# Loads of the first microseconds moved between queues, spare matmuls ahead of them, and the output stored by whole row blocks, in a two-layer encoder on one core

### What does this kernel compute?

```python
for l in range(DEPTH):                      # DEPTH = 2
    h = rmsnorm(x, norm_mix[l])
    proj = h @ w_in[l]                      # 1024 -> 1952 columns
    da_q, da_k, da_v, c_q, c_kv, k_rope = jnp.split(proj, IN_SPLITS, axis=-1)
    # rotary embedding of da_q and da_k by positions; lam from the four lambda vectors
    o_da = diff_attention(da_q, da_k, da_v, lam)
    o_da = rmsnorm(o_da, da_subln[l], SUBLN_EPS) * (1.0 - lambda_init)
    q = rmsnorm(c_q, mla_q_norm[l]) @ mla_w_uq[l]       # 256 -> 384
    kv = rmsnorm(c_kv, mla_kv_norm[l]) @ mla_w_ukv[l]   # 128 -> 768
    o_ml = softmax_attention(q, k, v_ml, MLA_QK_DIM ** -0.5)
    x = x + jnp.concatenate([o_da, o_ml], axis=-1) @ w_out[l]
    h = rmsnorm(x, norm_ffn[l])
    if l % 2 == 0:
        x = x + swiglu(h, ffn_w_gate[l // 2], ffn_w_up[l // 2], ffn_w_down[l // 2])
    else:
        x = x + moe_swiglu(h, moe_router[l // 2], moe_w_gate[l // 2], moe_w_up[l // 2], moe_w_down[l // 2])
return rmsnorm(x, norm_final)
```

### What was edited?

x is issued first, both halves by SyncE; the gain rows are issued by ScalarE. Positions, frequencies, lambda vectors and the small rows of layer 0 are issued by GpSimd after the first half of x has landed. The small rows get semaphores of their own, and small_loaded counts only w_uq and w_ukv. TensorE makes six matmuls whose result nobody reads before it turns the gain rows. At the end the two row sums and the two reciprocals are computed together, ahead of the scaling, and each row block is stored in one transfer when both of its halves are done.

```diff
             def load_rows(l):
-                sp.dma_start(latent_gain[:, 0:Q_RANK], ...).then_inc(small_loaded, 16)
-                sp.dma_start(latent_gain[:, Q_RANK:], ...).then_inc(small_loaded, 16)
-                sp.dma_start(sub_gain[:, :], ...).then_inc(small_loaded, 16)
-
-            def load_start():
-                sp.dma_start(pos_i[:, :], ...).then_inc(rope_in, 16)
-                sp.dma_start(freq[:, :], freqs.to_broadcast([P, FREQS])).then_inc(rope_in, 16)
-                for i, vec in enumerate((lq1, lk1, lq2, lk2)):
-                    sp.dma_start(lam_vecs[:, i, :, :], ...).then_inc(lam_in, 16)
+                sp.dma_start(latent_gain[:, 0:Q_RANK], ...).then_inc(rows_loaded, 16)
+                sp.dma_start(latent_gain[:, Q_RANK:], ...).then_inc(rows_loaded, 16)
+                sp.dma_start(sub_gain[:, :], ...).then_inc(rows_loaded, 16)
...
-                    if l == 0 and n == 1:
-                        load_start()
-                        load_rows(0)
                     if l == 0 and n == 2:
                         load_small(0)
...
-            sp.dma_start(x[:, 0, :], x_v[:, 0, :]).then_inc(x_loaded[0], 16)
-            for i, norm_w in enumerate((norm_mix, norm_ffn)):
-                sp.dma_start(gain_rows[...], ...).then_inc(gain_rows_loaded, 16)
+            for t in range(TOKS):
+                sp.dma_start(x[:, t, :], x_v[:, t, :]).then_inc(x_loaded[t], 16)
...
             for t in range(TOKS):
-                for half, done in enumerate((left_done, right_done)):
-                    part = slice(half * 512, (half + 1) * 512)
-                    sp.wait_ge(done, t + 1)
-                    sp.dma_start(out_v[:, t, part], h[:, t, part]).then_inc(out_stored, 16)
-            sp.wait_ge(out_stored, 16 * 2 * TOKS)
+                sp.wait_ge(left_done, t + 1)
+                sp.wait_ge(right_done, t + 1)
+                sp.dma_start(out_v[:, t, :], h[:, t, :]).then_inc(out_stored, 16)
+            sp.wait_ge(out_stored, 16 * TOKS)
...
+            pool.wait_ge(x_loaded[0], 16)
+            pool.dma_start(pos_i[:, :], ...).then_inc(rope_in, 16)
+            pool.dma_start(freq[:, :], freqs.to_broadcast([P, FREQS])).then_inc(rope_in, 16)
+            for i, vec in enumerate((lq1, lk1, lq2, lk2)):
+                pool.dma_start(lam_vecs[:, i, :, :], ...).then_inc(lam_in, 16)
+            pool.dma_start(latent_gain[:, 0:Q_RANK], ...).then_inc(first_rows, 16)
+            pool.dma_start(latent_gain[:, Q_RANK:], ...).then_inc(first_rows, 16)
+            pool.dma_start(sub_gain[:, :], da_subln[0:1].to_broadcast([P, DA_V])).then_inc(first_rows, 16)
...
-            sc.dma_start(x[:, 1, :], x_v[:, 1, :]).then_inc(x_loaded[1], 16)
+            for i, norm_w in enumerate((norm_mix, norm_ffn)):
+                sc.dma_start(gain_rows[...], ...).then_inc(gain_rows_loaded, 16)
...
                 for t in range(TOKS):
                     sc.wait_ge(row_summed, t + 1)
                     sc.activation(norm_sd[:, t:t + 1], mean_sq[:, t:t + 1], ACT.Sqrt, ...).then_inc(row_sd, 1)
+                for t in range(TOKS):
                     sc.wait_ge(row_r, t + 1)
                     sc.wait_ge(half_gained, t + 1)
...
-                ve.wait_ge(small_loaded, 80 * (l + 1))
+                ve.wait_ge((first_rows, rows_loaded)[l], 48)
...
-                def right(t):
+                def inverse(t):
 
                     ve.wait_ge(row_sd, t + 1)
                     ve.reciprocal(norm_r[:, t:t + 1], norm_sd[:, t:t + 1]).then_inc(row_r, 1)
+
+                def right(t):
+
                     ve.wait_ge(row_r, t + 1)
...
                 sum_row(0)
                 gain_left(0)
+                sum_row(1)
                 gain_left(1)
-                sum_row(1)
+                inverse(0)
+                inverse(1)
                 right(0)
                 right(1)
...
-                pe.wait_ge(small_loaded, 80 * (l + 1))
+                pe.wait_ge(small_loaded, 32 * (l + 1))
...
+            def keep_running(n):
+
+                for _ in range(n):
+                    pe.matmul(bank[7][:, 0:P], ident[:, :], before[:, :], start=True, stop=True)
+
             pe.wait_ge(consts, CONSTS)
+            keep_running(6)
             pe.wait_ge(gain_rows_loaded, 16 * 2)
```

More of the change, by code:

```diff
@@ L337, in encoder @@
         small_loaded, router_loaded = sem("small_loaded"), sem("router_loaded")
+        first_rows, rows_loaded = sem("first_rows"), sem("rows_loaded")
         out_stored = sem("out_stored")
@@ L424, in load_rows @@
             def load_rows(l):
-                sp.dma_start(latent_gain[:, 0:Q_RANK], mla_q_norm[l:l + 1].to_broadcast([P, Q_RANK])).then_inc(small_loaded, 16)
-                sp.dma_start(latent_gain[:, Q_RANK:], mla_kv_norm[l:l + 1].to_broadcast([P, KV_RANK])).then_inc(small_loaded, 16)
-                sp.dma_start(sub_gain[:, :], da_subln[l:l + 1].to_broadcast([P, DA_V])).then_inc(small_loaded, 16)
-            def load_start():
-                sp.dma_start(pos_i[:, :], positions.rearrange("o (t p) -> p (o t)", p=P),
-                             allow_slow_non_contiguous=True).then_inc(rope_in, 16)
-                sp.dma_start(freq[:, :], freqs.to_broadcast([P, FREQS])).then_inc(rope_in, 16)
-                for i, vec in enumerate((lq1, lk1, lq2, lk2)):
-                    sp.dma_start(lam_vecs[:, i, :, :], vec.unsqueeze(0).to_broadcast([P, DEPTH, DA_DIM])).then_inc(lam_in, 16)
+                sp.dma_start(latent_gain[:, 0:Q_RANK], mla_q_norm[l:l + 1].to_broadcast([P, Q_RANK])).then_inc(rows_loaded, 16)
+                sp.dma_start(latent_gain[:, Q_RANK:], mla_kv_norm[l:l + 1].to_broadcast([P, KV_RANK])).then_inc(rows_loaded, 16)
+                sp.dma_start(sub_gain[:, :], da_subln[l:l + 1].to_broadcast([P, DA_V])).then_inc(rows_loaded, 16)
             def load_first():
@@ L462, in attention @@
                     load(place, 4 + n, w_out_v[l, :, :, n * FB:(n + 1) * FB])
-            sp.dma_start(x[:, 0, :], x_v[:, 0, :]).then_inc(x_loaded[0], 16)
-            for i, norm_w in enumerate((norm_mix, norm_ffn)):
-                sp.dma_start(gain_rows[i * DEPTH * KC:(i + 1) * DEPTH * KC, :],
-                             norm_w.rearrange("l (c p) -> (l c) p", p=P)).then_inc(gain_rows_loaded, 16)
+            for t in range(TOKS):
+                sp.dma_start(x[:, t, :], x_v[:, t, :]).then_inc(x_loaded[t], 16)
             attention(0)
@@ L557, in _ @@
                       allow_small_or_imprecise_dtypes=True).then_inc(consts, 1)
+            pool.wait_ge(x_loaded[0], 16)
+            pool.dma_start(pos_i[:, :], positions.rearrange("o (t p) -> p (o t)", p=P),
+                           allow_slow_non_contiguous=True).then_inc(rope_in, 16)
+            pool.dma_start(freq[:, :], freqs.to_broadcast([P, FREQS])).then_inc(rope_in, 16)
+            for i, vec in enumerate((lq1, lk1, lq2, lk2)):
+                pool.dma_start(lam_vecs[:, i, :, :], vec.unsqueeze(0).to_broadcast([P, DEPTH, DA_DIM])).then_inc(lam_in, 16)
+            pool.dma_start(latent_gain[:, 0:Q_RANK], mla_q_norm[0:1].to_broadcast([P, Q_RANK])).then_inc(first_rows, 16)
+            pool.dma_start(latent_gain[:, Q_RANK:], mla_kv_norm[0:1].to_broadcast([P, KV_RANK])).then_inc(first_rows, 16)
+            pool.dma_start(sub_gain[:, :], da_subln[0:1].to_broadcast([P, DA_V])).then_inc(first_rows, 16)
         CONSTS = 7
@@ L720, in act_hi @@
                                   ACT.Copy).then_inc(aT_hi_ready, 1)
-            sc.dma_start(x[:, 1, :], x_v[:, 1, :]).then_inc(x_loaded[1], 16)
+            for i, norm_w in enumerate((norm_mix, norm_ffn)):
+                sc.dma_start(gain_rows[i * DEPTH * KC:(i + 1) * DEPTH * KC, :],
+                             norm_w.rearrange("l (c p) -> (l c) p", p=P)).then_inc(gain_rows_loaded, 16)
             sc.wait_ge(consts, CONSTS)
@@ L1629, in _ @@
             ins.then_inc(routed_ps, 1)
-            def keep_running(n):
-                for _ in range(n):
-                    pe.matmul(bank[7][:, 0:P], ident[:, :], before[:, :], start=True, stop=True)
             keep_running(18)
```

### What did one profiled run look like?

How to read it: one execution, slowest core, us unless ns; L and a number is a source line. 1 busy time by engine, 2 the same in 40 slices (tenths; PEclk the granted TensorE clock), 3 DMA queues, 4 the chain that set the end, 5 groups by cost and what they waited for, 6 DMA issues and landing times.

```text
span 1439.7 us, 19740 instructions
## 1 busy us (share of the span) xinstructions
PE 1399.7 (97%) x6633; PEld 1163.9 (81%) x6633; DVE 1158.5 (80%) x1360; ACT 999.9 (69%) x1271; POOL 1.6 (0%) x13
## 2 busy tenths in 40 slices
PE   7999999999899999999999999999999999999997
PEld 6778888888688888888788888878888888888885
DVE  6784655467777988987998899789989979988996
ACT  6375444453757886887778688778878777777785
POOL 0000000000000000000000000000000000000000
PEclk9999999999999999999999999999999999999999
DMA  8415554374069997998899799889979989997970
GB/s 298 167 55 181 196 201 158 123 246 171 21 234 362 386 374 294 387 378 310 330 391 376 285 388 386 308 319 396 381 288 388 378 315 362 391 383 287 387 290 31
DMA packets 155382, 417.51 MB, mean 290 GB/s; under 512 B 5024, under 2 KB 10944, under 8 KB 147392
## 3 DMA queue, kind: packets, MB, share of 16 engines
q1 hardware_dynamic: 155184, 416.37, 77.4%
q10 hardware_dynamic: 144, 0.52, 0.1%
HBM read 415.84 MB, written 1.05 MB: 290 GB/s over the span
## 4 chain that ended last, share of the span: by engine, by line
PE 90%; DVE 4%; issue 2%; ACT 1%; SPq 1%; DMA 1%; DVEq 0%; ACTq 0%
PE psum L1376 27%; PE psum L1378 27%; PE psum L1377 27%; PE psum L1580 2%; PE psum L1658 2%; DVE w_lo L904 1%; DMA w_ukv<-in_mla_w_ukv 1%; PE psum L1542 1%; PE psum L1566 1%; PE psum L1634 1%; PE psum L1463 0%; SPq L421 0%; ACT arena L675 0%; DVE neg_max L1033 0%; PE psum L1734 0%
## 5 line engine op out<-in xcount | busy, mean ns | idle before, releaser
L904 DVE TENSOR_TENSOR w_lo<-raw,w_hi 128x1024 fp32r<-128x1024 f32 (+2 forms) x454 | 527.6, 1208 | 103.1 <-ACT w_hi L588 99.5
L588 ACT ACTIVATE w_hi<-raw 128x1024 fp32r<-128x1024 f32 (+2 forms) x454 | 462.3, 1048 | 128.4 <-PE psum L1378 123.3
L904 DVE TENSOR_TENSOR w_lo<-arena,w_hi 128x1024 fp32r<-128x1024 f32 x336 | 392.6, 1220 | 26.9 <-ACT w_hi L588 24.1
L588 ACT ACTIVATE w_hi<-arena 128x1024 fp32r<-128x1024 f32 x336 | 345.9, 1059 | 47.2 <-PE psum L1378 44.4
L1376 PE MATMUL psum<-w_hi,g_hi 128*128 128x512 f32 x928 | 367.6, 396 | 6.1 <-DVE w_lo L904 5.0
L1378 PE MATMUL psum<-w_hi,g_lo 128*128 128x512 f32 x928 | 362.2, 390 | 0.0
L1377 PE MATMUL psum<-w_lo,g_hi 128*128 128x512 f32 x928 | 361.4, 389 | 0.0
L1376 PE MATMUL psum<-w_hi,y_hi 128*128 128x512 f32 x568 | 222.0, 391 | 1.1 <-DVE y_lo L1104 1.1
L1378 PE MATMUL psum<-w_hi,y_lo 128*128 128x512 f32 x568 | 221.6, 390 | 0.0
L1377 PE MATMUL psum<-w_lo,y_hi 128*128 128x512 f32 x568 | 221.0, 389 | 0.0
L1376 PEld LDWEIGHTS psum<-w_hi,g_hi 128*128 128x128 f32 x928 | 175.3, 189 | 41.4 <-DVE w_lo L904 5.9
(11 more groups left out here) (205 smaller groups left out, 909.4 us busy)
## 6 DMA issues: line engine op xcount, KB each, us to landing
raw<-in_moe_w_gate SPq DMA_DIRECT2D x28, 2048.0 KB, 9.7
raw<-in_moe_w_up SPq DMA_DIRECT2D x28, 2048.0 KB, 9.8
arena<-in_moe_w_up SPq DMA_DIRECT2D x28, 2048.0 KB, 9.5
arena<-in_moe_w_down SPq DMA_DIRECT2D x28, 2048.0 KB, 9.1
arena<-in_moe_w_gate SPq DMA_DIRECT2D x28, 2048.0 KB, 9.5
raw<-in_moe_w_down SPq DMA_DIRECT2D x28, 2048.0 KB, 9.4
raw<-in_w_in SPq DMA_DIRECT2D x6, 2048.0 KB, 13.8
raw<-in_ffn_w_gate SPq DMA_DIRECT2D x5, 2048.0 KB, 7.8
```

The costliest lines, as they stand in the source:

```text
L588: sc.activation(dst, src, ACT.Copy).then_inc(hi_ready, 1)
L904: ve.tensor_tensor(lo, src, hi, ALU.subtract).then_inc(lo_ready, 1)
```

### How long did it take before?

| | before |
|---|---|
| median of three runs | 1438.57 us |
| lowest, highest | 1436.52, 1443.3 us |
| the profiled execution | 1441.39 us, span 1439.7 us |
| TensorE busy | 1399.7 us, 97% |
| VectorE busy | 1158.5 us, 80% |
| ScalarE busy | 999.9 us, 69% |
| mean granted clock of TensorE | 0.993 |
| read from HBM | 415.84 MB |

### Faster or slower?

Slower: a run takes 0.65% more time than it did.

| | before | after |
|---|---|---|
| median | 1438.17 us (4 runs) | 1449.56 us (4 runs) |
| lowest, highest | 1436.52, 1443.3 us | 1447.49, 1450.7 us |
| ratio of after to before | | 1.0065, 95% interval 1.0044 to 1.0086 |
| the profiled execution's span | 1439.7 us | 1449.0 us |
| mean granted clock in it | 0.993 | 0.989 |

The change made the kernel slower: the medians lie 11.4 us apart, and the ratio is 0.65% above one. The predicted range, 1431.5 to 1440.5 us, did not hold it.

What follows compares the result with a forecast made beforehand. The prediction took the kernel as bound by TensorE (busy 97%) over most of its span. Gains of 0.5 + 1.0 + 0.5 + 0.6 = 2.6 us from 1438.57 us led to 1436.0 us, range 1431.5 to 1440.5 us.

Steps and rivals of the forecast that it cites:

- The start, 0.5 us: At the kernel's start: gains on ScalarE's queue and x alone first let the transposes begin about 0.5 us earlier.
- The spare matmuls, nothing: Before the first transposes of x: six spare products gain nothing, as the granted clock is already full there.
- The wait of VectorE for w_ukv, 1.0 us: In layer 0: with the small rows on their own semaphore, VectorE's 1.0 us wait for w_ukv goes.
- the clock behind it, 0.5 us: Behind TensorE's 2.1 us wait for latents in layer 0: clock dip costs about 1.5 us; 0.5 us counted as saved.
- The ending, 0.6 us: At the end: reciprocals together ready the second half row about 0.4 us earlier; with fewer store issues, together 0.6 us.
- the danger of GpSimd's queue: Near 20.8 us: positions and frequencies 8 us or more late delay the rotary tables, about 1446 us; chance of slower 0.07.

### Why was the prediction wrong?

**The main cause.** The change took nine small transfers (positions, frequencies, four lambda vectors, three rows) from SyncE's queue, where they stood behind the first two weight tiles, and gave them a queue of their own while those tiles were on their way. The 16 DMA engines serve both queues, so the weights had to share them: from 12 to 15 us GpSimd's 60 packets took 49.4% of the engines' time and the weights' 119 packets 27.0%, where 607 packets of the one queue had taken 104.6% before. The engines moved 118 GB/s instead of 389, and the second tile was taken up at 25.37 us instead of 17.37. It is shown by both directions: with only these transfers back on SyncE's queue the kernel took 1439.02 us against 1440.68 us before (ratio 0.9994); with them on GpSimd's queue but issued after the second tile, the tile was on time at 16.59 us and the ratio was 1.0028. Holding the third tile back instead left the second at 24.22 us and a ratio of 1.0047.

The changed kernel with the transfers on ScalarE's queue took 1448.24 us against 1438.39 us (ratio 1.0069). Its trace shows turns plainly, 250 packets of the weights and 250 of about 0.6 KB from the other queue in 3 us, and the tile at 24.77 us. So it takes neither GpSimd nor its software queue to delay the tile; a second queue with these transfers is enough, at a time when the first is on the critical path. How the time goes differs: GpSimd's packets held the engines long, while ScalarE's took only 13.8% of their time from 12 to 15 us, with 28% of it in no packet at all. Where that 28% went stays open.

**The start, 0.5 us: right, and a little more.** The prediction had the first transposes of x start 0.5 us earlier, when x has landed. They started at 5.63 us instead of 6.42 us, and between 5.38 and 6.28 us in the five kernels made from this one. What TensorE waited for last in this profile was still the second transfer of gains, until 5.45 us; the first half of x had landed by 4.53 us.

**The spare matmuls, nothing: read wrongly.** The prediction took the granted clock for full when the first transposes of x run, and gave the spare matmuls nothing. The column of the clock does read 1.00 there, but the transposes' own times say otherwise. The sixteen transposes, first of the kernel before, then of the one after:

```profile
6.42 3.51 PE L1463 MATMUL psum<-ident,x 128*128 128x128 f32 x16
```

```profile
5.63 1.97 PE L1469 MATMUL psum<-ident,x 128*128 128x128 f32 x16
```

The median transpose took 421 ns before and 273 ns after, behind the spare matmuls, and the first product with the weights started at 10.54 us instead of 11.70. In the five kernels made from this one, with the same spare matmuls, the sixteen took 2.03, 2.70, 2.78 and twice 3.67 us, so this gain does not come each time. No run leaves the spare matmuls out, so that they are its cause isn't shown. Some of it was paid back. Where TensorE had then waited 2.5, 2.6 or 6.3 us for the first weights (small transfers late, back on SyncE's queue, on ScalarE's queue), the granted clock fell to 0.50, the lower of its two levels (1.2 GHz of 2.4), and the products started 0.35 us apart instead of 0.19. In the change as made they ran at the full pace behind a wait of 2.9 us, so the wait alone doesn't decide it.

**The wait of VectorE for w_ukv, 1.0 us, and the clock behind it, 0.5 us: right as a mechanism, the clock too small as a term, and hidden.** The two kernels with the small transfers back on SyncE's queue and the rest of the start as changed show it. TensorE's wait for the latents fell from 2.1 us to 0.8 and 1.1 us, so about 1.0 us or a little more went, as forecast. The granted clock no longer fell behind it, and the stretch from the latents' transposes to the first score matmul took 31.8 us instead of 33.5 us: 1.7 us for the clock, where 0.5 us was forecast. In all, the first score matmul started 3.7 and 2.8 us earlier (64.9 and 65.8 instead of 68.6 us), where 0.5 + 1.0 + 0.5 = 2.0 us was forecast. In the change as made this stood under a loss of 7.0 us at the same transposes.

**The ending, 0.6 us: wrong in size.** The last scaled row block was ready 0.5 us earlier, counted from the first square (5.01 instead of 5.48 us), but a store of 512 KB landed 3.6 to 4.6 us after its issue (3.3 to 4.2 us in the other profiles), one of 256 KB 2.3 to 3.2 us in the kernel before. The ending took 9.56 to 9.68 us in four traces with merged stores and 10.17 us in the fifth, that of the change, against 9.71 us: about 0.1 us gained, or nothing.

**The step that failed.** The prediction saw the danger of GpSimd's queue from the side of its own transfers: that positions and frequencies might come late, with 1446 us as the price. They came in time; VectorE did not wait for them. It did not ask what these transfers do to those already on the way: its sum has no term for the weight tiles, which it let come at their old times, and the second one was taken up 8.0 us late. That stood as 7.0 us at the latents' transposes, against a gain of 2.6 us forecast for the whole kernel. That the time still lies within 2% of before, to which the prediction gave 0.83, is due to the length of the kernel and not to its reasoning. A row that bore on it was in the profile before, from 15 to 18 us, when little but the small transfers was in the queue:

```profile
DMA packets 833, 0.30 MB, mean 101 GB/s; under 512 B 430, under 2 KB 791, under 8 KB 833
```

Behind the tiles on SyncE's queue these transfers, 101 GB/s where the weights had moved at 389, did not delay the first two tiles. Beside those tiles they did much harm. The Trainium skill, "DMA: Bandwidth & Descriptors", part "Issuing engines are not separate DMA queues", says that transfers of several issuing engines run on the same 16 DMA engines and interleave; the traces with two busy queues agree (119 and 60 packets in the same 3 us on GpSimd's, 250 and 250 on ScalarE's).

**What stays open.** Of the 9.3 us between the two profiles, 5.4 us are there at the first score matmul. The rest comes later, where the instructions are the same: 1.6 us in the dense steps of layer 0, by the clock (below), 1.8 us in the experts, and 0.5 us in the ending. The 1.8 us are the size of one more dip of the clock: it reads 0.91 from 960 to 980 us in the profile after, where the profile before has no dip in that part of the experts. That the later part belongs to the change isn't shown. The kernel with the small transfers back on SyncE's queue, too, was 3.7 us ahead at its first score matmul and by its median only 1.7 us faster in all, within what the measurement can't tell from nothing.

### What carries over to other kernels?

Before you move small transfers to another queue to free the first, look at what is on its way at that moment: in these runs small transfers behind a critical tile in one queue did not delay it, while the same ones in a queue of their own did. If they must move, issue them when the critical tiles have landed and still ahead of their readers, or leave them; issued after the second tile they came late for VectorE, and the kernel was still 0.28% slower than before. And read a moved transfer both ways: when it comes, and what comes later for it. For the clock, look at the times of single matmuls beside its column, above all at the start.

### What did the runs show of the hardware?

A packet of GpSimd's queue held an engine far longer than one of ScalarE's: 304 packets with 10.7% of 16 engines' first 60 us are 338 ns each (0.107 x 60 x 16 / 304), about 1.8 KB in each, and the same tensors on ScalarE's queue were nearly all of 1488 packets with 3.5%, 23 ns each. When GpSimd's packets had less beside them, issued after the second tile, theirs were 249 ns each (7.9%). Spread over 16 engines the small transfers took 6.4 us of each engine on GpSimd's queue and 2.1 us on ScalarE's (10.7% and 3.5% of 60 us). The second tile was 8.0 and 7.4 us late. So the engine time of the small transfers could be most of the delay in the first case, and it doesn't explain it in the second.

The granted clock may or may not fall behind one and the same wait. TensorE waits 1.6 us for the first activation of the dense steps in every kernel. The 20 us from there, first of the kernel before, then of the one after:

```profile
145.00:165.00 20.00, 19.88 (x90) 16.51 (x91) 14.94 (x15) 9.56 (x11) 0.00 (x0) 1.00 0.59 211
```

```profile
150.40:170.40 20.00, 19.88 (x83) 16.35 (x84) 14.11 (x14) 8.91 (x11) 0.00 (x0) 0.91 0.60 211
```

The same work and the same wait, but 0.91 and 1.6 us lost in the second. It was 1.00 in the three profiles in which the wait ended at 145.0, 141.3 and 142.2 us, and 0.91 in the four in which it ended at 145.8, 149.2, 150.4 and 150.6 us. What decides it can't be read from these traces. In windows of 20 us, each profile has two to six below 1.00, and one such dip is as large as anything that this change had been meant to gain.

The column of the granted clock can read 1.00 while the products run at the slow pace. In the kernel with the third tile held back, it reads 1.00 from 12 to 15 us, but eleven instructions of TensorE stand there, as many as at 0.50 and not the sixteen of the kernel before; the products start 0.35 us apart until 17.3 us. The transposes of x at 421 ns in the kernel before are a second case.

```profile
12.00:15.00 3.00, 3.00 (x11) 2.89 (x10) 3.00 (x5) 2.91 (x5) 0.75 (x2) 1.00 0.90 147
```
